# A scan whose five engines follow one common order of stages: the tables of that order replaced

**Trace summary.** One profiled execution on the slowest core, in us unless ns is written; L12 is line 12 of the kernel. 1 busy time (PEld: TensorE's weight loads), 2 busy tenths in 40 slices (PEclk: granted clock), 3 DMA queues, 4 the chain that ended last, 5 costly groups with the idle time before them and its releaser, 6 DMA issues. The chain is left out here.

```text
span 1020.6 us, 20948 instructions; the slowest of 8 cores (1007.7 to 1020.6 us)
## 1 busy us (share of the span) xinstructions
PE 759.9 (74%) x8819; PEld 659.1 (65%) x8819; DVE 546.8 (54%) x1085; ACT 398.5 (39%) x805; POOL 286.1 (28%) x162
## 2 busy tenths in 40 slices
PE   0667489999449992567678777677727599999993
PEld 0666489999436540456667666566614499999993
DVE  5894227765444541486666677765227632333334
ACT  4562133442232330565554545544213243434330
POOL 3464333541000002100211120120015464555531
PEclk9899699999767996566776677876657899999997
DMA  7432323252210003322012211000047676556511
GB/s 218 124 104 88 80 78 88 73 163 57 71 46 0 6 7 78 103 70 57 20 39 54 55 54 49 7 13 14 23 127 263 188 211 203 192 179 194 177 43 41
DMA packets 81875, 93.35 MB, mean 91 GB/s; under 512 B 7445, under 2 KB 67413, under 8 KB 81783
## 3 DMA queue, kind: packets, MB, share of 16 engines
q1 hardware_dynamic: 81783, 92.03, 30.2%
HBM read 78.43 MB, written 13.58 MB: 90 GB/s over the span
## 5 line engine op out<-in xcount | busy, mean ns | idle before, releaser
L2073 POOL TENSOR_TENSOR ta_w_lo<-w_raw_in,ta_w_hi 128x2048 fp32r<-128x2048 f32 x22 | 103.8, 4742 | 71.8 <-ACT ta_w_hi L2119 71.8
L543 PE MATMUL fc_a<-h_hi,co_w_hi 128*128 128x390 f32 (+1 forms) x248 | 86.1, 347 | 23.9 <-POOL co_w_lo L265 11.1
L2328 PE MATMUL ta_A<-ta_x_hi,ta_w_hi 128*128 128x256 f32 x352 | 100.3, 285 | 1.4 <-DVE ta_x_lo L2226 1.4
L2328 PE MATMUL ta_A<-ta_x_lo,ta_w_hi 128*128 128x256 f32 x352 | 100.2, 285 | 0.0
L2328 PE MATMUL ta_A<-ta_x_hi,ta_w_lo 128*128 128x256 f32 x352 | 100.1, 284 | 0.0
L753 DVE SCALAR_TENSOR_TENSOR co_sh<-co_raw,co_mu_tile,co_sh 128x128 f32<-128x128 f32 (+2 forms) x152 | 67.3, 509 | 45.6 <-ACT co_sh L705 45.1
L543 PE MATMUL fc_a<-h_hi,co_w_lo 128*128 128x390 f32 (+1 forms) x248 | 84.6, 341 | 0.0
L543 PE MATMUL fc_a<-h_lo,co_w_hi 128*128 128x390 f32 (+1 forms) x248 | 84.5, 341 | 0.0
L2328 PEld LDWEIGHTS ta_A<-ta_x_hi,ta_w_hi 128*128 128x128 f32 x352 | 67.5, 192 | 2.7 <-DVE ta_x_lo L2226 1.8
L2328 PEld LDWEIGHTS ta_A<-ta_x_hi,ta_w_lo 128*128 128x128 f32 x352 | 67.4, 192 | 0.8
L2328 PEld LDWEIGHTS ta_A<-ta_x_lo,ta_w_hi 128*128 128x128 f32 x352 | 67.4, 191 | 0.0
(11 more groups left out here) (247 smaller groups left out, 2009.6 us busy)
## 6 DMA issues: line engine op xcount, KB each, us to landing
w_raw_in<-in_w_ffn_in SPq DMA_DIRECT2D x22, 1024.0 KB, 12.2
ta_raw_out<-in_w_ffn_out SPq DMA_DIRECT2D x11, 1024.0 KB, 7.4
co_w<-in_w_in SPq DMA_DIRECT2D x13, 512.0 KB, 5.8
sc_x<-scratch_chT SPq DMA_DIRECT2D x26, 256.0 KB
fr_x<-in_x SPq DMA_DIRECT2D x10, 512.0 KB, 3.9
w_raw_in<-in_w_out SPq DMA_DIRECT2D x4, 1024.0 KB, 16.6
sc_UV<-scratch_v SPq DMA_DIRECT2D x22, 128.0 KB, 3.0
scratch_chT<-co_sh SPq DMA_DIRECT2D x4, 576.0 KB, 4.7
```

Of the source, the lines that this page charges most:

```text
L543: last = nc.tensor.matmul(mm[:, group_bank(m, g), 0:cols.stop - cols.start], w[:, m % 2, k, :], x[:, k, cols], start=(j == 0), stop=(j == ...
L2073: nc.gpsimd.tensor_tensor(w_lo[:, i % 2, x, :], raw(i, x), w_hi[:, i % 2, x, :].bitcast(F32), ALU.subtract).then_inc(w_lo_done[x], 1)
L2328: last = nc.tensor.matmul(A[:, f % 4, x * OWN:(x + 1) * OWN], w[:, i % 2, x, (2 * k + q) * P:(2 * k + q + 1) * P], m[:, k, :], start=(j == ...
```

**Timings so far.**

| | before |
|---|---|
| time, median of 2 (us) | 1024.56 |
| the profiled execution's own time (us) | 1022.65 |
| its span on the slowest core, core 5 (us) | 1020.6 |
| PE busy in the span (us) | 759.9 (74%) |
| DVE busy (us) | 546.8 (54%) |
| ACT busy (us) | 398.5 (39%) |
| POOL busy (us) | 286.1 (28%) |
| spans of the 8 cores (us) | 1007.7 to 1020.6 |

**Computes.**

```python
def _wkv_step(S, xs):                      # one token, all heads
    r_t, w_t, k_t, v_t, kk_t, a_t = xs
    sa = einsum('zbhvk,zbhk->zbhv', S, -kk_t)
    S = S * w_t[..., None, :] + sa[..., :, None] * (kk_t * a_t)[..., None, :] + v_t[..., :, None] * k_t[..., None, :]
    return S, einsum('zbhvk,zbhk->zbhv', S, r_t)

def encoder_layer(x, lp, cos, sin):
    proj = x @ lp['w_in']
    y_rwkv = rwkv7_bidir(proj[..., :RWKV_IN_WIDTH], ...)      # the scan, 8 heads of 64, both directions
    y_attn = axial_gqa(...)                                   # attention
    mix = concatenate([y_rwkv, y_attn]) @ lp['w_out']
    x = layer_norm(DEEPNORM_ALPHA * x + mix, ...)
    gate, up = split(x @ lp['w_ffn_in'], 2)
    return layer_norm(DEEPNORM_ALPHA * x + (silu(gate) * up) @ lp['w_ffn_out'], ...)
```

**Patch.** The numbers in the three tables, and with them the order of the stages within each kind, are replaced. The stages, their instructions, waits and buffers are as before, and so are the three numbers that place the loads and stores of the scan on the DMA queue.

```diff
-PREP = (("splitw", -2.0), ("kd", -1.7136), ("tanhw", -1.4721), ("tanha", -1.4548), ("gate", -1.3739), ("logits", -1.3591), ("cum", -1.2973),
-        ("lift", -1.2811), ("decay", -1.199), ("tB", -1.1305), ("bonus", -1.0845), ("tC", -1.0467), ("eye", -1.0023), ("rkd", -0.995),
-        ("outbn", -0.9757), ("turn0", -0.8916), ("outT0", -0.886), ("outT1", -0.8775), ("turn1", -0.8543), ("outbt", -0.8029), ("turnbn", -0.7929),
-        ("tK", -0.7078), ("tR", -0.6811), ("gram0", -0.6165), ("mask00", -0.5894), ("mask01", -0.5847), ("A1", -0.5372), ("gram1", -0.5367),
-        ("A0", -0.5), ("first0", -0.4972), ("mask11", -0.4859), ("mask10", -0.4511), ("first1", -0.3443))
-LEVEL = (("x0", -0.2013), ("y1", -0.1676), ("z1", -0.1357), ("t1", 0.2655), ("mask1", 0.29), ("add1", 0.381), ("z2", 0.3938), ("y2", 0.3942),
-         ("mask2", 0.4606), ("t2", 0.509), ("add2", 0.6472), ("z3", 0.6475), ("y3", 0.6927), ("mask3", 0.7437), ("t3", 0.811), ("add3", 0.8207),
-         ("z4", 0.9539), ("y4", 1.2136), ("mask4", 1.3223), ("t4", 1.3491), ("add4", 1.3865), ("y5", 1.5201), ("mask5", 1.6279), ("t5", 1.6799),
-         ("add5", 1.7867))
-BACK = (("drive", 1.6951), ("U1_0", 1.6979), ("carry0", 1.7682), ("solve0", 1.8733), ("U0", 1.9447), ("state0", 2.0372), ("H0", 2.1126),
-        ("U1_1", 2.1653), ("U1", 2.3237), ("carry1", 2.3495), ("out", 2.403), ("solve1", 2.427), ("emit", 2.5295), ("state1", 2.6552), ("H1", 2.6673))
+PREP = (("splitw", -1.9777), ("lift", -1.4378), ("kd", -1.432), ("tanhw", -1.4237), ("logits", -1.374), ("cum", -1.3544), ("tB", -1.2949),
+        ("tanha", -1.2906), ("tC", -1.2871), ("tK", -1.2646), ("tR", -1.2607), ("gate", -1.2598), ("decay", -1.2012), ("bonus", -1.1608),
+        ("turn0", -1.0819), ("rkd", -1.0621), ("outbn", -1.005), ("turn1", -0.9374), ("outT0", -0.9101), ("outT1", -0.888),
+        ("mask00", -0.877), ("turnbn", -0.8526), ("eye", -0.8442), ("mask01", -0.8056), ("outbt", -0.8017), ("mask10", -0.7954),
+        ("mask11", -0.7784), ("gram0", -0.6981), ("gram1", -0.5885), ("A0", -0.549), ("first0", -0.5323), ("first1", -0.4396),
+        ("A1", -0.142))
+LEVEL = (("x0", -0.3263), ("mask1", -0.1798), ("y1", -0.1604), ("z1", -0.0662), ("t1", 0.0655), ("add1", 0.1113), ("z2", 0.1741),
+        ("mask2", 0.1926), ("add2", 0.2902), ("y2", 0.3147), ("t2", 0.499), ("mask3", 0.6294), ("z3", 0.6443), ("y3", 0.665),
+        ("add3", 0.7541), ("t3", 0.8252), ("z4", 1.0823), ("y4", 1.0966), ("mask4", 1.1126), ("add4", 1.1934), ("t4", 1.3618),
+        ("mask5", 1.4425), ("y5", 1.5135), ("add5", 1.6472), ("t5", 1.7173))
+BACK = (("drive", 1.7656), ("carry0", 1.7851), ("solve0", 1.865), ("U1_0", 1.9283), ("H0", 1.9818), ("U0", 1.9823), ("state0", 2.0436),
+        ("carry1", 2.308), ("U1_1", 2.3142), ("U1", 2.396), ("solve1", 2.4353), ("H1", 2.4538), ("emit", 2.5205), ("state1", 2.6074),
+        ("out", 2.657))
```

**Outcome.** Run time went down by 5.2%.

The new kernel takes 968.36 us (median of 11 runs), the kernel before beside it 1022.91 us (10 runs). The ratio is 0.9475, 95% interval 0.9452 to 0.9498: 5.3% faster, where 1010 us and a range down to 985 us had been forecast. Its profiled run had spans of 954.9 to 964.3 us on the 8 cores.

A forecast was written before the change was run, and what follows sets the result against it. The prediction held the scan bound by no engine's work but by semaphore waits under fixed issue orders. 1024.5 us, less 18 ahead of tl and 5 ahead of carry, plus 9 for tighter gaps, gave about 1010 us, range 985 to 1034.

The forecast's parts named there:

- The scan is bound by no engine's work, the rest is waiting: Scan: in three 30 us stretches TensorE is busy 21 to 23 us, VectorE 19 to 24, ScalarE 15 to 17; rest semaphore waits.
- Half of the 36.5 us ahead of the tl matmuls goes, 18 us: Between yl and tl of rounds 2 to 5: TensorE's room grows 1.8 us on average, so 18 us of idle goes.
- 5 of the 13.3 us ahead of the carry goes, as the room from a unit's last state to the next unit's first carry grows: Between state1 and the next carry0: room grows from 0.113 to 0.178 table units, taking 5 us off TensorE's idle time.
- About 9 us back where gaps get tighter: t2 to y3, t4 to y5, carry0 to solve0: each about half a microsecond tighter over 11 units, costing about 9 us.
- The 101.1 us that ScalarE's input waited for the carry: ScalarE's existing 101.1 us wait on the carry, cited beside the tighter gaps that give about 9 us back.
- VectorE, early in its new order, stands at H1 or mask5, and masks and additions queue behind it: Strongest slower way: VectorE awaits TensorE's state1 or y5; 2 us more per unit, about 1047 us; slower by over 2%: 0.12.

**Why the forecast had the direction but not the size.**

**The main cause of the measured outcome.** The kernel went from 1022.9 to 968.4 us because the new tables make TensorE's and VectorE's orders fit each other: they stand less often, and for less long, at a stage whose input the other has queued late. From the first to the last carry (TensorE's product with the state) that takes 54.6 us off the slowest core: 33.8 us of TensorE's idle time (73.5 to 39.6 us) and 20.8 us of its busy time (203.35 to 182.56 us for the same matmuls), as the mean granted clock rises from 0.71 to 0.81. That the fit is the cause of most of it, and not a better order on one engine, three comparisons show: the new order on TensorE alone made the kernel 5.1% slower, the new orders on all the others alone 1.4% faster (by medians), both 5.3% faster; in the new tables, moving one stage of VectorE (the fourth round's addition, back to ahead of the first Gram mask) lost 2.8 of the 5.3 points (by medians); and in the old tables three moves, one each on TensorE, VectorE and ScalarE, made it 1.3% slower (0.4 to 2.1%), while with VectorE's order made to follow in two more places it became 3.1% faster. What ScalarE's and GpSimd's new orders give by themselves was not separated, and of the 5.3 points 2.2 are not traced to single stages.

**"The scan is bound by no engine's work, the rest is waiting": right of the idle time, but not the whole.** TensorE idled 73.5 of the 276.8 us. But its busy time was no fixed amount either: in the kernel before it spent 149.1 us of the stretch at half clock (mean of the cores) and was busy 129.2 of them, so that the clock set much of the pace there.

**"Half of the 36.5 us ahead of the tl matmuls goes, 18 us": too small, and from the wrong cause.** (yl and tl are TensorE's two products of round l of the solve; VectorE masks the first and adds the second.) In the stretch it fell from 35.2 to 8.2 us, by 27.0. The forecast read this from the distances between yl and tl in the tables. Round by round (idle over the whole scan, mean of the cores) the distances don't carry it: t1's shrank from 0.43 to 0.23 units and its idle time fell from 10.0 to 1.0 us, t3's grew from 0.12 to 0.16 and its idle time rose from 1.3 to 10.8; only t2 and t4 did as was thought (0.11 to 0.18 units and 12.1 to 0.1 us; 0.14 to 0.27 and 10.5 to 0.0). What counted for t1 and t2 was something else standing in front: in the old order VectorE's mask1, which t1 needs, stands behind H0 (the addition to the state), and ScalarE's copy z2, which t2 needs, behind U1 (its input to the solve). In the old tables, moving just those two ahead and t4 behind y2 took the idle time ahead of t1, t2 and t4 from 32.6 to 6.5 us, with y1, t1, y2 and t2 where they were. The Trainium skill's page "TensorE: Matmul & The Clock Gate", section "Architectural detail: the array is 16× 32×32, not 1× 128×128", calls the queues of ScalarE and VectorE strict FIFO. The trace of the new tables with that one addition early agrees: a Gram mask of 0.39 us stood behind the addition while VectorE waited 0.74 us for it, though the mask's own input was there when that wait began.

**"5 of the 13.3 us ahead of the carry goes, as the room from a unit's last state to the next unit's first carry grows": right in sum, in part by luck.** It fell by 4.7 us on the slowest core. By the mean of the cores the unit's first carry, the one meant, lost more (10.3 to 3.6 us), and the second, of which nothing was said, gained (2.3 to 5.1).

**"About 9 us back where gaps get tighter": wrong in place.** y3, y5 and solve0 (the product that the input U1 goes into), the three stages named, together idle 1.8 us more (mean of the cores). New waits came ahead of others, 22.4 us in all: t3 (1.3 to 10.8 us) and y2 (0.3 to 7.3) now wait for VectorE, and y1 (0.0 to 5.9) for ScalarE's copy A (3.6) and VectorE's transpose (1.9). VectorE is busy 83% of the stretch (184.01 of 222.20 us) where it was 62% (172.57 of 276.80). The largest, t3, goes with something that the forecast did not look at: VectorE's copies z3, which t3 needs, now run beside a product of GpSimd in most units and take 1.66 us a unit in place of 0.79, over 11 units 9.6 us. (Not all of that has to become a wait: with VectorE's fourth addition moved early they are as long, and t3 waits 5.2 us.) The 101.1 us that ScalarE's input waited for the carry, taken for a danger, did no harm that shows: the input was placed early. It is 30.1 us now.

**Left out: the state's product waiting for ScalarE's U** (the solution, copied), 16.3 us in the list of waits before and 4.7 after. It was in the trace and not in the sum. What took it away is only partly known: in the new tables, with the transpose turn0 alone put back from between solve0 and state0, the idle time ahead of state0 rose by 5.8 of the 13.2 us that it had lost by the mean of the cores, and the sum over all stages by 2.1 us.

**Left out, and the largest single miss: the clock.** The sum priced idle time only, and the matmuls as if they took what they took before. They took 20.8 us less. The profile of before showed the room: 0.67 to 0.73 in three stretches of 30 us. The time at half clock fell from 149.1 to 79.1 us of the stretch (mean of the cores), and from kernel to kernel the busy time follows it. The new tables with the one addition out of step show how a wait and the clock go together: TensorE stood 1.11 us, worked under a microsecond, stood 1.69 us, the clock fell from 1.00 to 0.50 and stayed there for 17.1 us of nearly unbroken matmuls, and over the stretch 5.3 us more idle time came with 48 us more at half clock (79.1 to 127.2). The clock falls about once a unit without that change too; that the waits decide how long it stays high is argued from these kernels, not shown. The Trainium skill's page "TensorE: Matmul & The Clock Gate", section "What's actually happening", says that the array's clock has two levels and that recent activity sets which; in the stretch every record of all eight traces is at 1.00 or 0.50, so the trace agrees on both levels. In the forecast 18 us ahead of tl, 5 ahead of the carry and 9 back made 14 us. The idle time fell by 33.8 us and the busy time by 20.8.

**"VectorE, early in its new order, stands at H1 or mask5, and masks and additions queue behind it": the feared way did not come.** VectorE's wait at its addition to the state rose only from 10.9 to 12.7 us, and its wait at the masks of the rounds fell from 19.6 us to 2.4. But it was the right kind of danger: with the new order on TensorE alone, and with the old tables' t4 (and two other stages) moved but not VectorE's fourth addition, TensorE came to wait 26.4 and 20.1 us for Gram masks (2.0 before), and the kernels took 5.1% and 1.3% longer.

**What to carry to other kernels.**

Where several in-order engines walk interleaved stages, a stage's place on one engine can't be judged alone: for each wait look at what stands ahead of the giver in the giver's own queue, and move both, or the wait comes back elsewhere (here the waits ahead of three stages fell from 32.6 to 6.5 us and the kernel gained nothing until two more stages moved). The Trainium skill's page "Perfetto Trace Analysis", section "Optimization Strategy", advises to find the gaps of the engine in question and to make what they wait for come sooner; the old tables with five stages moved agree (3.1% faster), and with three of them moved (1.3% slower) they show that the sum of the gaps has to be read again after each. And where the granted clock is well under 1, price a regular wait of TensorE at more than its length: over this stretch 33.8 us less idle time came with 20.8 us less in the matmuls. That price is of these kernels, not a rule: the idle time's sum alone did not rank them by clock.

**What the runs showed of the hardware that was not expected.**

- With one addition of VectorE out of step in the new tables, two waits of TensorE of 1.11 and 1.69 us close to each other were followed by 17.1 us at half clock, though TensorE was busy 16.50 of these. In the new kernel itself the clock fell after 13.6 us at full clock in which TensorE was busy 10.01 us and waited 1.4 us at most, and stayed low for 10.3 us in which TensorE was busy throughout. With the addition out of step TensorE idled 45.8 us of the stretch at a mean clock of 0.74; in the old tables with five stages moved it idled more, 58.3 us, at a higher clock, 0.79, on the same chip. Which pattern of waits costs the clock is left open.
- Some of VectorE's instructions take longer when one of GpSimd runs at the same time, and the order of the stages sets which ones meet it. On all 8 cores the product tK (128x512) took 1430 ns in the 64 cases of the kernel before in which a GpSimd instruction overlapped it, and 685 ns in the other 24; in the new kernel none of 88 met one, and they took 683 ns. The subtraction in splitw (33x512) went the other way: 689 ns in all 88 cases before, and 1441 ns in the 56 of 88 that now meet GpSimd. The small copies zl (32x64) took 187 ns alone and 723 ns on average beside GpSimd (176 of 1408 cases now, 12 before), so their mean rose from 187 to 259 ns on the slowest core (27.7 to 38.3 us for the same 148). In sum VectorE's busy time rose by 11.4 us for the same work.
- The kernel before took 1022.9 us beside the new kernel and 1034.7 and 1035.8 us beside the experiments, which is as much as some of the effects told of here, so only ratios of times were compared. The traces show where it lies: in the six experiments' traces the clock was granted at 0.81 for 86 to 118 us of a core's time on average, all of it behind the carries, and in the traces of the kernels before and after it never was.
